# Two-layer hybrid trunk: the pre-norm scale of each FFN applied to its gate tiles after the products

## The diff under test

- For the FFNs, `hdn` is now the rounded `x` times the norm's gain, without the token's scale. The scale `r2row` is multiplied onto each gate tile as VectorE reads it from PSUM (`scaled`), and Silu then works on the copy in SBUF. The up tiles stay unscaled; the scale that this leaves in the output cancels in the norm behind it, whose epsilon becomes a row (`eps_row`).
- The squares of `x` are taken by ScalarE and added by VectorE while the first pair is multiplied; one product with ones sums them between the two gate tiles of the second pair.
- The cross sums remain only at the two bridges from an FFN into the mixers (`post == 0`).
- Gate and up tiles alternate between two sets of four PSUM banks (`pair_bank`).
- The first two weight slots of an FFN are split ahead of its start (`whead2`, `first_ready`); the very first FFN has its own order (`first_of_all`).
- Half of `x_prompt` is loaded first on SyncE's queue; the loads of recurrent states in layer 0 wait until four pairs are done. Ring positions are renumbered.

The core of the diff, with leading spaces and blank lines cut:

```diff
+whead2 = {1: SxR[:, 0:SLOT], POS_FFN[1] + 1: arenaR[:, 14 * T:14 * T + SLOT]}
 def high(pos):
+    if pos in whead2:
+        return whead2[pos]
...
+def pair_bank(q, t, n):
+    return 4 * (q % 2) + 2 * t + n
...
+    sp.dma_start(xtok_s[:, 0:1, :], I["x_prompt"].rearrange("o (c p) d -> p (o c) d", p=P)[:, 0:1, :])\
+        .then_inc(sem("x_loaded"), 16)
...
+    def first_ready(l, tr, base, outs, dones):
+        slot_ready(l, base + 1)
+        for k in range(KT):
+            hold(sem("hdn_high"), tr * 8 + k + 1)
+            for n in range(2):
+                for t in range(2):
+                    mm(outs[n][t], high(base + n)[:, slot_cols(k, t)], hdnR[:, k, :], k == 0, False)
+                    mm(outs[n][t], ring_low(l, base + n)[:, slot_cols(k, t)], hdnR[:, k, :], False, False)
+        first_lows(l, tr, base, outs, dones)
+        for t in range(2):
+            for k in range(KT):
+                g = mm(outs[1][t], high(base + 1)[:, slot_cols(k, t)], yR[:, k, :], False, k == KT - 1)
+            g.then_inc(sem(dones[1]), 1)
...
+    def first_of_all(outs, dones):
+        hold(sem("weights_high"), 1)
+        for k in range(KT):
+            hold(sem("hdn_high"), k + 1)
+            for t in range(2):
+                mm(outs[0][t], high(0)[:, slot_cols(k, t)], hdnR[:, k, :], k == 0, False)
+        slot_ready(0, 0)
...
-        def pair(pos, tile0, j):
+        def pair(q, pos, tile0, j, total=False):
             for n, done in enumerate(("gate_done", "up_done")):
                 slot_ready(l, pos + n, j)
                 for t in range(2):
-                    hold(sem("h_done" if n else "silu_done"), tile0 + t + 1)
-                    product(ps[:, 2 * t + n, 0:T], pos + n, t, KT, hdnR, yR)\
+                    hold(sem("h_done" if n else "gate_scaled"), tile0 + t - 1)
+                    if total and n and t:
+                        hold(sem("x_summed"), 2 * u)
+                        hold(sem("r2_ready"), 3 * l + 2 * f + 1)
+                    product(ps[:, pair_bank(q, t, n), 0:T], l, pos + n, t, KT, hdnR, yR)\
                         .then_inc(sem(done), 1)
...
+                    if total and not n and not t:
+                        pe.wait_ge(sem("x_summed"), 2 * u - 1)
+                        mm(ps[:, SUM_BANK, 0:T], ones, ssum[:, :]).then_inc(sem("norm_sum"), 1)
...
+        outs = [[ps[:, pair_bank(0, t, n), 0:T] for t in range(2)] for n in range(2)]
+        if l == 0 and f == 0:
+            first_of_all(outs, ("gate_done", "up_done"))
+        else:
+            first_ready(l, 3 * l + 2 * f, base, outs, ("gate_done", "up_done"))
...
-        more = l * 3 + post < 3 * DEPTH - 1
         pe.wait_ge(sem("squares_added"), s)
         mm(ps[:, 4, 0:T], ones, ssum[:, :], True, False)
-        if more:
-            pe.wait_ge(sem("sums_added"), s)
+        if post == 0:
+            pe.wait_ge(sem("sums_added"), crossed_sums(l, KT - 1))
...
-        if more:
-            pe.wait_ge(sem("crossed"), n)
+        if post == 0:
...
+    def upper_x(tr, i, k):
+        act.wait_ge(sem("x_done"), KT * tr + k + 1)
+        A(hdn[:, k, :].bitcast(F32R), x[:, k, :], ACT.Copy, scale=gn[:, i // 6, i % 6, k:k + 1]).then_inc(sem("hdn_high"), 1)
...
             return
-        next_upper((tr + 1) // 3, after)
-        act.wait_ge(sem("sum_ready"), tr + 1)
-        root(l, s0[:, :], r2row[:, :], "r2_ready")
-        upper_hdn(tr + 1)
+        if post:
+            for k in range(KT):
+                upper_x(tr + 1, 6 * l + 2 * post + 2, k)
+        else:
+            next_upper((tr + 1) // 3, after)
+            act.wait_ge(sem("sum_ready"), l + 1)
+            root(l, s0[:, :], r2row[:, :], "r2_ready")
+            upper_hdn(l)
...
         def silus(i0):
             for t in range(2):
-                act.wait_ge(sem("gate_done"), i0 + t + 1)
-                act.wait_ge(sem("h_done"), i0 + t - 1 + H_CREDIT)
-                A(sg[:, t, :], ps[:, 2 * t, 0:T], ACT.Silu).then_inc(sem("silu_done"), 1)
+                act.wait_ge(sem("gate_scaled"), i0 + t + 1 + H_CREDIT)
+                A(sg[:, t, :], sg[:, t, :], ACT.Silu).then_inc(sem("silu_done"), 1)
+        i0, u = l * 2 * FT + f * FT, 2 * l + f + 1
+        upper(l, base + 2)
+        for n in range(4):
+            ks = slice(2 * n, 2 * n + 2)
+            g = A(squares[:, ks, :], x[:, ks, :], ACT.Square)
+        g.then_inc(sem("x_squared"), 1)
+        upper(l, base + 3)
+        act.wait_ge(sem("norm_sum"), 5 * l + 3 * f + 1)
+        root(l, ps[:, SUM_BANK, 0:T], r2row[:, :], "r2_ready")
         act.preload_act_table_set("silu_and_others")
-        i0 = l * 2 * FT + f * FT
-        upper(l, base + 2)
         silus(i0)
-        upper(l, base + 3, free=up_used(l, f, 0))
...
+            next_upper(l + 1, 1)
...
+    def lows_x(tr, i):
+        for k in range(KT):
+            dve.wait_ge(sem("hdn_high"), tr * 8 + k + 1)
+            g = STT(yR[:, k, :], x[:, k, :], gn[:, i // 6, i % 6, k:k + 1], hdn[:, k, :], ALU.mult, ALU.subtract)
+            if k % 4 == 3:
+                g.then_inc(sem("hdn_low"), 1)
...
             link(l, TT(ys, ys, bc(rrow[:, :], 1, n), ALU.mult))
             TT(xs, xs, ys, ALU.add).then_inc(sem("x_done"), n)
-            if not last:
+            if p == 0:
                 if ks[0] == 0:
-                    dve.wait_ge(sem("r2_ready"), tr + 2)
+                    dve.wait_ge(sem("r2_ready"), 3 * l + 2)
                 dve.wait_ge(sem("x_done"), KT * (tr + 1) + ks[-1] + 1)
                 for k in ks:
                     normed(tr + 1, 6 * l + 2 * p + 2, k)
-        if not last:
+        if p == 0:
             low_halves(tr + 1)
             lower_weights((tr + 1) // 3, after)
...
+        def scaled(q, i, t):
+            dve.wait_ge(sem("gate_done"), i + 1)
+            TT(sg[:, t, :], ps[:, pair_bank(q, t, 0), 0:T], r2row[:, :], ALU.mult).then_inc(sem("gate_scaled"), 1)
...
-        i = l * 2 * FT + f * FT
+        i, u = l * 2 * FT + f * FT, 2 * l + f + 1
         lower_weights(l, base + 2)
+        dve.wait_ge(sem("x_squared"), u)
+        for w in (4, 2):
+            link(l, TT(squares[:, 0:w, :], squares[:, 0:w, :], squares[:, w:2 * w, :], ALU.add))
+        TT(ssum[:, :], squares[:, 0, :], squares[:, 1, :], ALU.add).then_inc(sem("x_summed"), 1)
+        lower_weights(l, base + 3)
         if f == 1:
             dve.wait_ge(sem("stored_ret"), (l + 1) * NB * 16)
-        hidden(i, 0, 0)
-        hidden(i + 1, 1, 1)
-        lower_weights(l, base + 3)
+        dve.wait_ge(sem("r2_ready"), 3 * l + 2 * f + 1)
+        for t in range(2):
+            scaled(0, i + t, t)
+        if f == 0:
+            CP(s0[:, :], ps[:, SUM_BANK, 0:T])
+        TS(eps_row, ps[:, SUM_BANK, 0:T], EPS / P, EPS * EPS * D / P, ALU.mult, ALU.add)\
+            .then_inc(sem("x_summed"), 1)
+        for t in range(2):
+            hidden(0, i + t, t, t)
         with dve.Fori(0, PAIRS // 2) as j:
             for t in range(2):
                 i = l * 2 * FT + f * FT + j * 4 + 2 * t + 2
+                for n in range(2):
+                    scaled(1 + t, i + n, n)
                 lower_weights(l, base + 2 * t + 4, j=j)
-                hidden(i, j * 4 + 2 * t + 2, 0)
-                hidden(i + 1, j * 4 + 2 * t + 3, 1)
+                for n in range(2):
+                    hidden(1 + t, i + n, j * 4 + 2 * t + 2 + n, n)
...
-        if l:
-            hold(sem("gate_done"), l * 2 * FT + 8)
+        hold(sem("gate_done"), l * 2 * FT + 8)
```

More of the change, by code:

```diff
@@ L531, in ring_pos, with ring_low @@
         def ring_pos(l, pos):
-            s, i = pos % RING, pos // RING
-            per = PER_SLOT - (1 if s == (POSITIONS - 1) % RING else 0)
-            return s, (l * per + i + 1) * 16
+            g = l * N_POS + pos
+            return g % RING, (g // RING + 1) * 16
+        def ring_low(l, pos):
+            return ringR[:, (l * N_POS + pos) % RING]
         ctx.enter_context(nc.allow_non_contiguous_dma(reason="a few small states with heads or features on partitions"))
@@ L656, in _, with slot_cols, first_lows @@
             hdnR = hdn[:, :, :].bitcast(F32R)
+            def slot_cols(k, t):
+                return slice(k * 256 + t * P, k * 256 + t * P + P)
+            def first_lows(l, tr, base, outs, dones):
+                for half in range(2):
+                    hold(sem("hdn_low"), tr * 2 + half + 1)
+                    for t in range(2):
+                        for k in range(4 * half, 4 * half + 4):
+                            g = mm(outs[0][t], high(base)[:, slot_cols(k, t)], yR[:, k, :], False, k == KT - 1)
+                        if half:
+                            g.then_inc(sem(dones[0]), 1)
             def first(l, tr, base, outs, dones):
[L660 to L661 removed]
                 def part(k):
                     for t in range(2):
[L665 to L666 removed]
+                        mm(outs[0][t], high(base)[:, slot_cols(k, t)], hdnR[:, k, :], k == 0, False)
```

(143 more changed lines are left out.)

109 lines of the change are left out of this document (52 added, 57 removed).

## The computation

```python
def swiglu(h, wg, wu, wd):
    return (jax.nn.silu(h @ wg) * (h @ wu)) @ wd

for l in range(DEPTH):                    # DEPTH = 2, x is 288 tokens x 1024
    hdn = rmsnorm(x, ns[0])
    x = x + 0.5 * rmsnorm(swiglu(hdn, w_gate[0], w_up[0], w_down[0]), ns[1])
    hdn = rmsnorm(x, ns[2])
    mix, st_new = token_mixers(hdn, pos, p, st, chunk)
    x = x + rmsnorm(mix, ns[3])
    hdn = rmsnorm(x, ns[4])
    x = x + 0.5 * rmsnorm(swiglu(hdn, w_gate[1], w_up[1], w_down[1]), ns[5])
```

## The kernel as it stood

| what | value |
|---|---|
| time, median of 3 | 1427.83 us |
| span of the profiled execution | 1426.9 us |
| TensorE matmul busy | 1353.5 us, 95% |
| VectorE busy | 843.4 us, 59% |
| ScalarE busy | 591.6 us, 41% |
| high part of a weight slot, ScalarE L1527 | 1872 ns, mean of 166 |
| low part of a weight slot, VectorE L2007 | 2239 ns, mean of 166 |
| chain that ended last: TensorE | 89% |

### Its profile

One profiled execution on the slowest core, in us unless ns is written; L12 is line 12 of the kernel. 1 busy time (PEld: TensorE's weight loads), 2 busy tenths in 40 slices (PEclk: granted clock), 3 DMA queues, 4 the chain that ended last, 5 costly groups with the idle time before them and its releaser, 6 DMA issues.

```text
span 1426.9 us, 28125 instructions
## 1 busy us (share of the span) xinstructions
PE 1353.5 (95%) x11460; PEld 1286.3 (90%) x11460; DVE 843.4 (59%) x1276; ACT 591.6 (41%) x880; POOL 93.1 (7%) x137
## 2 busy tenths in 40 slices
PE   5999998999998899999989999989999898999996
PEld 3999998999976799999989999989998687999995
DVE  6555546776646865554575555577673578555454
ACT  4333334564335543333443334446423455333342
POOL 5500000000020003000003000000000200200000
PEclk9999999999988999999999999989998898999997
DMA  7955454333411345545447454534323223555440
GB/s 218 206 154 175 151 166 156 116 122 92 132 35 33 118 135 181 175 145 164 141 144 208 153 171 163 163 119 141 97 92 89 50 66 113 168 176 167 151 154 34
DMA packets 205370, 193.84 MB, mean 136 GB/s; under 512 B 28736, under 2 KB 203348, under 8 KB 205152
## 3 DMA queue, kind: packets, MB, share of 16 engines
q1 hardware_dynamic: 200432, 184.50, 42.2%
q0 software_dynamic: 3920, 6.09, 2.3%
q10 hardware_dynamic: 928, 1.95, 0.4%
HBM read 186.32 MB, written 6.19 MB: 135 GB/s over the span
## 4 chain that ended last, share of the span: by engine, by line
PE 89%; DVE 6%; ACT 2%; issue 2%; DMA 1%; ACTq 0%; DVEq 0%
PE ps L641 87%; PE ps L644 2%; DVE ring_r L2007 1%; DMA big<-in_x_prompt 1%; DVE y L2016 1%; DVE x L2077 1%; DVE y L2076 0%; DVE er L2050 0%; DVE er L2060 0%; ACT hdn L1807 0%; DVE big L2473 0%; ACT hdn L1543 0%; ACT lnr L1551 0%; DVE lastT L2637 0%; DVE big_r L2007 0%
## 5 line engine op out<-in xcount | busy, mean ns | idle before, releaser
L2007 DVE TENSOR_TENSOR ring_r<-ring,whigh_r 128x2048 fp32r<-128x2048 f32 (+1 forms) x166 | 371.5, 2239 | 333.8 <-ACT whigh_r L1527 333.5
L1527 ACT ACTIVATE whigh_r<-ring 128x2048 fp32r<-128x2048 f32 (+1 forms) x166 | 310.7, 1872 | 338.1 <-PE ps L641 337.8
L641 PE MATMUL ps<-hdn,ring_r 128*128 128x288 f32 x2016 | 335.6, 299 | 0.0
L641 PE MATMUL ps<-hdn,whigh_r 128*128 128x288 f32 x1888 | 307.0, 303 | 1.0 <-DVE ring_r L2007 1.0
L641 PEld LDWEIGHTS ps<-hdn,ring_r 128*128 128x128 f32 x2016 | 295.9, 192 | 0.2
L641 PEld LDWEIGHTS ps<-hdn,whigh_r 128*128 128x128 f32 x1888 | 271.7, 192 | 3.6 <-issue 1.7
L641 PE MATMUL ps<-y_r,whigh_r 128*128 128x288 f32 x1792 | 274.0, 296 | 0.0
L641 PEld LDWEIGHTS ps<-y_r,whigh_r 128*128 128x128 f32 x1792 | 250.7, 188 | 0.0
L641 PE MATMUL ps<-big_r,whigh_r 128*128 128x288 f32 x800 | 127.6, 298 | 0.1
L641 PEld LDWEIGHTS ps<-big_r,whigh_r 128*128 128x128 f32 x800 | 113.0, 188 | 1.1 <-issue 0.5
L641 PE MATMUL ps<-arena_r,whigh_r 128*128 128x288 f32 x704 | 109.4, 296 | 0.0
(11 more groups left out here) (444 smaller groups left out, 1246.1 us busy)
## 6 DMA issues: line engine op xcount, KB each, us to landing
ring<-in_ffn_w_gate SPq DMA_DIRECT2D x44, 1024.0 KB, 5.4
ring<-in_ffn_w_up SPq DMA_DIRECT2D x44, 1024.0 KB, 5.3
ring<-in_ffn_w_down SPq DMA_DIRECT2D x32, 1024.0 KB, 5.2
ring<-in_w_in SPq DMA_DIRECT2D x30, 1024.0 KB, 5.2
ring<-in_ffn_w_down SPq DMA_DIRECT2D x16, 768.0 KB, 4.5
ring<-in_w_out SPq DMA_DIRECT2D x8, 1024.0 KB, 5.3
cst<-in_const POOLq DMA_DIRECT2D x1, 1953.5 KB, 10.1
big<-in_x_prompt ACTq DMA_DIRECT2D x2, 512.0 KB, 9.0
```

The lines of the kernel that those rows point to most:

```text
L641: return pe.matmul(out, lhsT, rhs, start=start, stop=stop, **k)
L1527: A(high(pos)[:, 0:rows * 256], ring[:, s, 0:rows * 256], ACT.Copy)\
L2007: return TT(out, in_, high, ALU.subtract)
```

## Measured

The edit saved 1.6% of the run time.

The changed kernel takes 1405.54 us (median of 4, 1404.65 to 1406.55) against 1428.3 us for the kernel before (1427.78 to 1430.36): a ratio of 0.9842, 95% interval 0.9828 to 0.9856, or 22.8 us less. Its profiled execution has a span of 1402.7 us and took 1404.85 us.

A forecast was written before the change was run, and what follows sets the result against it. TensorE was taken to bound the kernel, so only gaps could pay: 1427.8 - 14 (bridges) - 3 (clock) - 9 (start) + 7 (added costs) = 1409 us. The forecast was 1408 us, range 1398 to 1417.

The forecast's parts named there:

- TensorE is the bound, and only gaps can pay: In an FFN's flow TensorE is busy 100 of 100 us; the number of products stays, so only waits can shrink.
- The bridges: At three of five bridges the next product starts 3.4 us earlier and later hdn gaps go: about 14 us less.
- the gaps between the first tiles of `hdn`: Behind each changed bridge, some 1.3 us of starts and stops go, since VectorE no longer normalises between additions.
- The clock: Behind a changed bridge, the shorter gap might spare TensorE's reduced clock: up to 3 us each, 3 counted in all.
- The start: Before the first product, x lands perhaps 3 us earlier and the wait for its norm goes: 9 us less counted.
- the chain: Near each FFN's start, sum through root, scaled gates, Silu and two weight splits outlasts covering products by 1.2 us: 5 us added.
- the weight loads: At the kernel's start, loads may now come late, so the gain was counted as 9 us, less than the gap.
- The added costs: In the FFNs, four sums with ones and the work near each start that products fail to cover: 7 us added.
- the sums: Four added products with ones, summing squares in the FFNs: 2 us added.
- The rival: VectorE's step before every Silu delays the next gate slot: about 1447 us; chance of slower by over 0.2%: 0.05.

## Afterwards

### Why the prediction was right, and where its terms were wrong

**The main cause.** The kernel takes 22.8 us less chiefly because the first products of three FFNs no longer wait for the token's scale and for the cross sums that it needs: these three bridges take 11.9 us instead of 23.6, about half of the gain. With scale and cross sums left out there and nothing else of the change in the kernel, the bridges took 12.4 us and the kernel 1413.3 against 1428.0. Of those 14.7 us only some 12 are the wait's: in that run's profile the bridges are 11.2 us shorter and the FFNs behind them 0.7, while the mixers, which its edit did not touch, were 5.7 us quicker too.

**TensorE is the bound, and only gaps can pay: right.** Its flow is 754 matmuls in 100 us after and 753 before.

**The bridges: right in size, with one reason wrong.** The prediction had the product behind the bridge start 3.4 us earlier and the gaps between the first tiles of `hdn` go, 1.3 us per bridge. Measured, a changed bridge takes 4.0 us instead of 7.4 to 8.1, and the first 12 us behind it hold 79 matmuls instead of 53 to 62; over three bridges these 63 matmuls are 8.4 us at 0.133 us each, where the prediction had 3.9 for the gaps and 3 for the clock. It put the end of those gaps down to VectorE, which no longer normalises between its additions. That was not enough: with VectorE freed but the second slot split late again, the 12 us held 54 to 61 matmuls, and the kernel took 1415.7 us, 10 us more than the changed kernel (part of that is the 1.9 us of splitting that then stood between two tiles of `hdn`). The second cause of the gain is the split ahead, which keeps TensorE fed from tile to tile.

**The clock: right in size, for another reason.** The prediction asked whether the shorter gap would spare the lowered clock, and counted 3 us. In both profiles of the changed kernel the gap of 2.6 to 2.7 us did not spare it: at the bridge into layer 1 the first seven matmuls came some 0.13 us apart and the next ones 0.24 us. The Trainium skill, in "TensorE: Matmul & The Clock Gate", section "What's actually happening", has the clock at 1.2 or 2.4 GHz by how busy the engine has been; the 0.24 and 0.13 us per matmul agree with two such levels. The clock came back sooner, 0.86 over 12 us against 0.62 to 0.73 before, where TensorE was kept fed, and stayed at 0.61 to 0.72 where the same gap was followed by a late slot. Whether such a gap lowers the clock is not settled by its length: in the profile of the run with one split moved ahead of the Silus, two of three bridges with the same gap kept a clock of 1.00.

**The start: nearly right; the chain behind it took it back.** The prediction counted 9 us. The first product began 7.8 us earlier (6.4 in the second pair of profiles), though `x` was there at 10.8 and 12.1 us instead of 12.4 and 12.3, hardly the 3 us earlier that were foreseen: most of it is the norm that is no longer waited for. But the first FFN gave back 3.9 to 5.0 us, and 1.4 to 3.9 remained. The loss was not at the weight loads, as the prediction feared, but at its other term, the chain from the sum of squares to the next slot: 2.88 us of wait in the first FFN, and the clock down to 0.72 behind it. With the slot's split moved ahead of the Silus, start and first FFN took 234.4 us against 242.0 to 242.9 in the kernel before, about 8 of the 9 us (one profile). The wait is 1.5 us longer there than in the other FFNs; the rows of the first have a table load of 1.28 us between ScalarE's logarithm and exponential, those of the others none.

**The added costs: the sums over-counted, the chain under-sized.** Predicted were 2 us for four sums and 5 us for the chain, from products that fall 1.2 us short of covering it in each FFN. The sums put 0.27 us each into TensorE's flow, 1.1 us in all. The chain cost 7.0 us in four waits, 2.9 and three times 1.4, and in the first FFN the lowered clock besides. With the slot's split moved ahead of the Silus those waits fell to 0.5 us and the kernel took 1399.95 us, 5.6 less by the medians; that run's profile is 11.1 us shorter, of which some 2.5 are the clock spared behind two bridges. So the chain's price lies between 5.6 and about 8.6 us.

**The mixers: not foreseen, and luck.** They gave 4.7 to 6.2 us in two pairs of profiles, where the prediction had nothing. In three of the four layers profiled of the kernel before, one block of 24 matmuls took about 4.5 us instead of 2.61, about 2 us each; since that kernel ran it at both speeds, this is not shown to be the change's work. Together with the bridges, which gave somewhat more than their term, they made up for the chain's higher price, so that the forecast of 1408 came out near 1405.5.

**VectorE's step before each Silu: no cost in flow.** The rival was 1 us short in each of 40 pairs. VectorE went from 54.6 to 61.8 us of 100, and TensorE stayed at 100 of 100.

### What to carry to other kernels

A factor that is constant along the contraction can be put on after the product; what it buys is the wait at the head of the chain, not the multiplications. Whatever is moved off the head still has a date on which its result is needed: follow the new chain to the next buffer that it frees, and put work that doesn't depend on it (here the split of the next slot) ahead of it in the engine's order. After a gap, have enough work ready to keep TensorE busy between the arriving tiles; here that was worth 8 to 10 us, nearly as much as the 11.7 us of the three shorter gaps. And when a kernel with one part of a change gains what the part should give, look in its stages for where the gain lies: of 14.7 us here, a part lay in the mixers, which the edit had not touched.

### What the runs showed of the hardware that was not expected

After a gap of 2.6 to 2.7 us the clock fell at all six changed bridges in two profiles of the changed kernel, but at one of three in the profile of the run with one split moved, at the same gap; the other two kept a clock of 1.00 and ran 88 and 89 matmuls in 12 us. At those seven bridges it fell only when seven to eleven matmuls had already started 0.13 us apart. How soon it rose again went with what TensorE did next: over the first 12 us the granted clock was 0.86 with 79 matmuls, and 0.61 to 0.72 with 54 to 61 where the next slot came late.

A table load of 1.28 us stood between ScalarE's logarithm and its exponential in the first FFN, and not in the later ones, where the set with both had been named ahead. The Trainium skill, in "ScalarE: Activation LUTs", section "What ACT_TABLE_LOAD costs", gives about 1283 ns for a load, which this trace confirms. The drain of about 1380 ns that it adds for every switch does not show here: the exponential began 1.31 us after the logarithm's end (36.80 to 38.11 us). Its section "Table sets: the hidden batching unit" counts one load for a logarithm followed by an exponential; here there were two in the first FFN, one ahead of each, so in this kernel that holds only where the set with both is asked for.
